# Six merge units per period at fixed slots, the merge bank copied out by ScalarE

### What is the reference?

```python
for _ in range(DEPTH):
    h = rmsnorm(x, g_mix)
    z = h @ w_in                              # q | k | v | f | gate_a | gate_f
    ...
    o = diff_attention(q, k, v, lam)          # 6 heads, two maps each: a = p1 - lam * p2
    o = rmsnorm(o, g_subln) * (1.0 - LAMBDA_INIT)         # the head norm
    branch_a = o.reshape(b, s, ATTN_V_WIDTH) @ w_attn_branch
    fm = fourier_mix(f).reshape(b, s, FOURIER_WIDTH)
    branch_f = fm @ w_four_branch
    merged = gate_a * branch_a + gate_f * branch_f
    x = x + merged @ w_out
    h2 = rmsnorm(x, g_ffn)
    x = x + (jax.nn.silu(h2 @ w_gate) * (h2 @ w_up)) @ w_down
return rmsnorm(x, g_final)
```

### What was edited?

Units start at slots 0, 4, 8, 14, 20 and 26 of each period, the first at slot 14 of period 7, so all 96 units of three blocks lie in the loop. ScalarE copies each part out of the bank (`take`) to one of two pairs of float32 tiles; the bank is free when the copy ends, and VectorE gates or adds from the tiles. The second pair is made of xr[2] and q2b. The head norm's sum of squares and its root move from slots 23 and 24 to 6 and 7, its scaling from 27 to 10. The logs, the ratio and the combines move one slot or so later. Up to 9 products may be filled into a slot, where it was 7. Loads get later slots where a buffer would not be free.

```diff
     for tb in range(3):
-        begin = 32 * (6 * tb + 7) + 29
+        begin = 32 * (6 * tb + 7) + 12
+        at = [32 * p + x for p in range(24 + 1) for x in (0, 4, 8, 14, 20, 26) if 32 * p + x >= begin]
         for u in range(32):
-            t = begin + 6 * u
-            if t >= 764:
-                t = 768 + 5 * (u - (764 - begin + 5) // 6)
-            if t < 796:
-                start[tb * 32 + u] = t
+            start[tb * 32 + u] = at[u]
...
             ready = 4 * min(8, (g - 9) // 3 + 1)
+            if s < 6:
+                ready = min(ready, (32 * (g - 8) + 25) // 26)
             due = 32 if last else max(0, 4 * ((g - 13) // 3 + 1))
             here = []
-            while i < 32 and (i < due or (i < ready and load + 2 <= 7)):
+            while i < 32 and (i < due or (i < ready and load + 2 <= 9)):
...
     def evicted7(n, kind):
+        if n < n_mid:
+            return taken.when(kind, n)
...
+    raw = [(M1, M2), (xr[2], q2b)]
...
-            if t == 4 and s >= 2:
+            if t == 4:
+                w.wait_ge(*lned.when(s, 0))
+            elif t == 0 and s >= 2:
                 w.wait_ge(*root.when('ln', s - 2))
-            elif t == 4:
-                w.wait_ge(*lned.when(s, 0))
             elif t == 0 and s > 0:
...
             w.wait_ge(*sqd.when(s))
-            if s < n_steps - 2:
-                w.wait_ge(*lned.when(s + 2, 0))
+            if s < n_steps - 1:
+                w.wait_ge(*lned.when(s + 1, 1))
             else:
-                w.wait_ge(*lned.when(n_steps - 1, 1))
-                if s == n_steps - 1:
-                    w.wait_ge(*root.when('ln', s - 1))
+                w.wait_ge(*root.when('ln', s - 1))
...
-                if x == 1 and p > 0:
+                if x == 2 and p > 0:
                     ones_product(p - 1, 6)
-                if x == 2 and p > 0:
+                if x == 3 and p > 0:
                     ones_product(p - 1, 7)
-                if x == 23 and p >= 2:
+                if x == 6 and p >= 2:
                     sum_squares(p - 2)
...
+        def take(n, kind):
+            tb, _, dc = unit_kind(n)
+            w.wait_ge(*product.when(kind, n))
+            if kind == 'o':
+                w.wait_ge(*(resid.when(n - 2) if dc > 1 else merged.when('m', tb * 32 + 15)))
+                dst = (M1, M2)[dc % 2]
+            else:
+                if dc > 1:
+                    w.wait_ge(*merged.when('m', n - 2))
+                elif tb > 0:
+                    w.wait_ge(*ssq.when(tb - 1, 0, 15))
+                    for i in range(3):
+                        w.wait_ge(*x2_out[i].when(tb * 16 - 3 + (i - tb * 16) % 3))
+                dst = raw[dc % 2][kind == 'f']
+            e.copy(out=dst[:], in_=pb[7][:]).then_inc(*taken.mark(kind, n))
...
-        squares = {start[n] + 4: n for n in start if n % 32 >= 16}
+        squares = {start[n] + 5: n for n in start if n % 32 >= 16}
+        takes = {}
+        for n, t in start.items():
+            if n % 32 < 16:
+                takes[t + 1], takes[t + 3] = (n, 'a'), (n, 'f')
+            else:
+                takes[t + 2] = (n, 'o')
...
+                if t in takes:
+                    take(*takes[t])
...
-                if x == 3 and p > 0:
+                if x == 4 and p > 0:
                     log_sum(p - 1, 1)
-                if x == 4 and p > 0:
+                if x == 5 and p > 0:
                     ratio_of(p - 1)
-                if x == 6 and p > 0:
+                if x == 7 and p >= 2:
+                    rms(p - 2)
+                if x == 9 and p > 0:
...
-                if x == 24 and p >= 2:
-                    rms(p - 2)
...
+            one = raw[dc % 2][0] if n < n_mid else M1
             w.wait_ge(*gate_in[c % 2].when(c))
-            w.wait_ge(*product.when('a', n))
-            if c > 0:
-                w.wait_ge(*merged.when('m', n - 1 if dc else n - 17))
-            e.tensor_tensor(out=M1[:], in0=bank[:], in1=gates[c % 2][:, 0, :], op=ALU.mult).then_inc(*merged.mark('a', n))
+            w.wait_ge(*(taken if n < n_mid else product).when('a', n))
+            if n >= n_mid:
+                w.wait_ge(*(merged.when('m', n - 1) if dc > 0 else resid.when(95)))
+            e.tensor_tensor(out=one[:], in0=one[:] if n < n_mid else bank[:], in1=gates[c % 2][:, 0, :], op=ALU.mult).then_inc(*merged.mark('a', n))
...
+            one, two = raw[dc % 2] if n < n_mid else (M1, M2)
             w.wait_ge(*gate_in[c % 2].when(c))
-            w.wait_ge(*product.when('f', n))
-            e.tensor_tensor(out=M2[:], in0=bank[:], in1=gates[c % 2][:, 1, :], op=ALU.mult).then_inc(*merged.mark('f', n))
+            w.wait_ge(*(taken if n < n_mid else product).when('f', n))
+            e.tensor_tensor(out=two[:], in0=two[:] if n < n_mid else bank[:], in1=gates[c % 2][:, 1, :], op=ALU.mult).then_inc(*merged.mark('f', n))
...
+            w.wait_ge(*(taken if n < n_mid else product).when('o', n))
             w.wait_ge(*xr_in[m % 3].when(m))
-            e.tensor_tensor(out=xr[m % 3][:], in0=bank[:], in1=xr[m % 3][:], op=ALU.add).then_inc(*resid.mark(n))
+            src = (M1, M2)[dc % 2] if n < n_mid else bank
+            e.tensor_tensor(out=xr[m % 3][:], in0=src[:], in1=xr[m % 3][:], op=ALU.add).then_inc(*resid.mark(n))
...
-                first[t + 2], second[t + 4] = n, n
+                first[t + 3], second[t + 5] = n, n
             else:
-                outs[t + 3], sums[t + 5] = n, n
+                outs[t + 4], sums[t + 7] = n, n
...
-                if x >= 4 and x % 3 == 1 and x <= 25 and p > 0:
-                    combine_maps(p - 1, (x - 4) // 3)
+                if x >= 5 and x % 3 == 2 and x <= 26 and p > 0:
+                    combine_maps(p - 1, (x - 5) // 3)
...
-                if x == 27 and p >= 2:
+                if x == 10 and p >= 2:
                     normalise(p - 2)
...
-                g_at.setdefault(t - 7, []).append(tb * 16 + dc)
+                g_at.setdefault(max(t - 7, start[n - 2] + 6) if dc > 1 else t - 7, []).append(tb * 16 + dc)
                 if dc == 0:
                     y_at[t - 5] = tb
             else:
-                x_at.setdefault(t - 7, []).append(tb * 16 + dc)
-                s_at.setdefault(t + 5, []).append(tb * 16 + dc)
+                x_at.setdefault(max(t - 7, start[n - 3] + 9) if dc > 2 else t - 7, []).append(tb * 16 + dc)
+                s_at.setdefault(t + 6, []).append(tb * 16 + dc)
```

More of the change, by code:

```diff
@@ L974, in mixing_stage @@
     product = sig("m_product")
+    taken = sig("taken")
     merged = sig("merged")
@@ L1410, in gate_four @@
                 w.wait_ge(*product.when('o', tb * 32 - 1))
-            e.tensor_tensor(out=mT[:, dc, :], in0=M1[:], in1=M2[:], op=ALU.add).then_inc(*merged.mark('m', n))
+            e.tensor_tensor(out=mT[:, dc, :], in0=one[:], in1=two[:], op=ALU.add).then_inc(*merged.mark('m', n))
         def residual(n, bank):
@@ L1415, in residual @@
             m = tb * 16 + dc
-            w.wait_ge(*product.when('o', n))
+            w.wait_ge(*(taken if n < n_mid else product).when('o', n))
             w.wait_ge(*xr_in[m % 3].when(m))
-            e.tensor_tensor(out=xr[m % 3][:], in0=bank[:], in1=xr[m % 3][:], op=ALU.add).then_inc(*resid.mark(n))
+            src = (M1, M2)[dc % 2] if n < n_mid else bank
+            e.tensor_tensor(out=xr[m % 3][:], in0=src[:], in1=xr[m % 3][:], op=ALU.add).then_inc(*resid.mark(n))
         def square_sum(n):
@@ L1611, in load_x @@
                 w.wait_ge(*sq_done.when(old // 16, 0, old % 16))
+            if m % 3 == 2 and m < 48:
+                w.wait_ge(*merged.when('m', tb * 32 + 15))
             e.dma_start(out=xr[m % 3][:], in_=g.xT[dc, tb // 2, :, tb % 2 * 512:tb % 2 * 512 + 512]).then_inc(*xr_in[m % 3].mark(m))
```

### What does the profiler show before the change?

One profiled execution on the slowest core, in us unless ns is written; L12 is line 12 of the kernel. 1 busy time (PEld: TensorE's weight loads), 2 busy tenths in 40 slices (PEclk: granted clock), 3 DMA queues, 4 the chain that ended last, 5 costly groups with the idle time before them and its releaser, 6 DMA issues.

```text
span 4766.2 us, 60413 instructions; the slowest of 8 cores (4751.1 to 4766.2 us)
## 1 busy us (share of the span) xinstructions
PE 4384.3 (92%) x19568; PEld 1913.3 (40%) x19568; DVE 2664.2 (56%) x3771; ACT 1451.3 (30%) x1844; POOL 320.2 (7%) x556
## 2 busy tenths in 40 slices
PE   5889999999898888898899897899999999999997
PEld 1334444444343333343343333344444444444443
DVE  3866434233623768777777765566662247776212
ACT  3112333211114776566566540111110011111000
POOL 0000000000000010000000001000000000000000
PEclk8999999999999999999999998999999999999998
DMA  7866545487763885455455446755555666665454
GB/s 208 171 138 123 121 110 120 95 188 158 149 166 102 152 158 158 141 170 168 144 171 167 145 156 220 175 89 89 89 87 137 162 146 125 130 132 100 89 107 132
DMA packets 314080, 665.70 MB, mean 140 GB/s; under 512 B 41009, under 2 KB 116785, under 8 KB 313266
## 3 DMA queue, kind: packets, MB, share of 16 engines
q0 software_dynamic: 68992, 260.08, 32.1%
q1 hardware_dynamic: 184114, 343.03, 23.8%
q10 hardware_dynamic: 60672, 58.74, 4.0%
HBM read 808.48 MB, written 111.15 MB: 193 GB/s over the span
## 4 chain that ended last, share of the span: by engine, by line
PE 77%; DVE 10%; issue 5%; DMA 4%; ACT 2%; SPq 1%; DVEq 0%; ACTq 0%; POOL 0%; POOLq 0%
PE ps L1812 22%; PE ps L362 13%; PE ps L1836 13%; PE ps L402 7%; PE ps L1127 6%; PE ps L1089 5%; PE ps L1102 3%; PE ps L1154 3%; PE ps L1137 2%; DMA x_scr<-c_xr 2%; PE ps L380 1%; DVE c_p L1368 1%; PE ps L1066 1%; PE ps L1146 1%; DVE c_ga L1352 1%
## 5 line engine op out<-in xcount | busy, mean ns | idle before, releaser
L1243 ACT ACTIVATE c_p<-ps 128x1024 bf16<-128x1024 f32 x768 | 774.1, 1024 | 412.0 <-PE ps L1089 351.3
L1812 PE MATMUL ps<-e_h,e_c 128*128 128x512 bf16 x3520 | 776.8, 380 | 7.2 <-DVE e_c L1895 6.6
L362 PE MATMUL ps<-b_h,b_c 128*128 128x512 bf16 x2720 | 618.4, 385 | 63.3 <-ACT b_tx L523 57.1
L1836 PE MATMUL ps<-e_a,e_w 128*128 128x512 bf16 x2816 | 608.1, 379 | 0.0
L1089 PE MATMUL ps<-c_q,c_k 128*128 128x512 bf16 x1536 | 467.8, 391 | 63.8 <-ACT c_p L1243 61.3
L1812 PEld LDWEIGHTS ps<-e_h,e_c 128*128 128x128 bf16 x3520 | 344.6, 98 | 425.4 <-issue 12.2
L362 PEld LDWEIGHTS ps<-b_h,b_c 128*128 128x128 bf16 x2720 | 268.1, 99 | 400.1 <-issue 92.5
L1836 PEld LDWEIGHTS ps<-e_a,e_w 128*128 128x128 bf16 x2816 | 275.6, 98 | 332.2
L1127 PE MATMUL ps<-c_p,c_v 128*128 128x512 bf16 x1536 | 400.1, 386 | 1.7 <-DVE c_p L1370 1.7
L1812 PE MATMUL ps<-e_h,e_w 128*128 128x512 bf16 x1408 | 320.3, 381 | 14.8 <-DVE c_xr L1418 14.4
L1089 PEld LDWEIGHTS ps<-c_q,c_k 128*128 128x128 bf16 x1536 | 141.9, 99 | 292.6 <-issue 155.4
(11 more groups left out here) (159 smaller groups left out, 4200.7 us busy)
## 6 DMA issues: line engine op xcount, KB each, us to landing
e_w<-w_gu POOLq DMA_DIRECT2D x176, 512.0 KB, 6.9
b_x<-xT SPq DMA_DIRECT2D x110, 512.0 KB, 7.5
b_w<-w_z POOLq DMA_DIRECT2D x100, 512.0 KB, 9.7
c_v<-v_scr SPq DMA_DIRECT2D x192, 256.0 KB, 3.7
c_w<-w_scr SPq DMA_DIRECT2D x92, 512.0 KB, 4.2
e_w<-w_dn POOLq DMA_DIRECT2D x64, 512.0 KB, 7.1
b_w<-w_v POOLq DMA_DIRECT2D x48, 512.0 KB, 9.7
c_k<-k_scr SPq DMA_DIRECT2D x96, 192.0 KB, 4.5
```

Source lines behind the costliest of these rows:

```text
L362: ins = e.matmul(pb[use % 6][:], lhsT=lhs(k), rhs=hop[HOP[P]][:, c, k, :], start=first and k == 0, stop=k == 7, skip_group_check=True)
L1243: e.activation(out=pg[place[s][n]][:, c2:c2 + 2, :], in_=psc[x % 2][:, :, :], func=AF.Exp, scale=scale).then_inc(*exped.mark(s, x))
L1812: ins = e.matmul(bank((hf, ff, b))[:], lhsT=lhs[:, k, :], rhs=h_ops[:, c, k, :], start=first and k == 0, stop=k == 7, skip_group_check=True)
L1836: ins = e.matmul(bank(('d', hf, dc, j))[:], lhsT=wslot(key)[:, ff % 16, :], rhs=aT[:, ff, j * 512:(j + 1) * 512], start=ff == 0, stop=ff = ...
```

### How long did it take before?

| | us |
|---|---|
| median of 3 runs | 4775.62 (4768.66 to 5305.66) |
| profiled execution | 4768.03, slowest core's span 4766.2 |
| TensorE busy | 4384.3 (92%) |
| VectorE busy | 2664.2 (56%) |
| ScalarE busy | 1451.3 (30%) |
| merge stretch, periods 7 to 24 | about 1830 to 2860 |
| tail | about 2860 to 3065 |
| ScalarE, one exponent 128x1024, mean | 1.024 |
| ScalarE, one log out of a bank, 128x512, mean in 2180 to 2540 | 0.592 |
| VectorE, one multiply of a combine and its add, mean | 1.218 and 1.225 |

### Did it help?

Faster: a run takes 1.7% less time than it did.

The changed kernel takes 4696.43 us, median of 10 runs, against 4775.85 us, median of 10, for the kernel before: ratio 0.9833, 95% interval 0.9814 to 0.9852, so about 79 us less. Forecast were 4725 us in a range of 4685 to 4770. The two profiled executions, 4768.03 and 4699.14 us, lie 69 us apart.

A forecast was written before the change was run, and what follows sets the result against it. The prediction took TensorE to set the time, so only its idle time could go: 40 + 15 - 8 = 47 us in the loop plus 3 us in the tail, 50 us in all, so about 4725 us, range 4685 to 4770.

The forecast's parts named there:

- Where the change acts TensorE sets the time, so only its idle time can go.: From 1830 to 2860 us: TensorE, busy 327.94 of 360 us, sets the time; only its 95.7 us of waits can go.
- The bank's waits: Merge stretch: TensorE's waits until VectorE has gated or added out of the one merge bank; 40 of 44.7 us go.
- Exponent waits halved: Early slots of the merge stretch: scores wait 30.0 us for ScalarE's exponents; half, 15 us, is won back.
- 8 us of new waits on VectorE: Loop: values newly wait 8 us for VectorE, whose queue gets three units beside combines of 2.44 us.
- The sum for the loop: Loop: 40 us of bank waits plus 15 of exponent waits less 8 of new waits, 47 us gained.
- The tail: After the loop: four output products leave, their 14 us of TensorE work stays, about 10 us of waits stand; 3 us gained.
- The rival: Slots 5 to 26: VectorE falls behind, values wait some 4 us in each of 18 periods, 72 us; 4800 us; no chance given.

### Why was the prediction right in direction and range, and where its sizes missed?

The main cause of the gain is that two things were done together: ScalarE copies the one merge bank out at once, and the work was laid out anew in slots that a held bank would not have allowed. The copies alone, in the old slots, gave 19 us; the new slots alone, with VectorE still working out of the bank, gave nothing measurable (ratio 0.9989, interval 0.9969 to 1.0008); together they gave 79 us. In six steady periods: 355.8 us before, 348.9 to 352.0 with the copies alone (four cores), 355.7 with the slots alone, 335.5 with both. "Slots" stands for a bundle, and its parts were taken back one at a time with the copies kept: units spread evenly over the period cost 16 us, the last four output units back in the tail 19, the head norm back at its late slots (which moves three units out too) 23, at most 7 products in a slot in place of 9 some 25. Each alone moved TensorE's waits from one engine's row to another's: with the copies alone the bank's 39.8 us fell to 2.5 while exponents, row sums and the norm rose from 78.7 to 115.3; with the slots alone exponents fell from 52.7 to 19.8 and the bank rose from 40.4 to 69.0. More than a third of the gain of both together, 26 of 67 us on core 4, is busy time: TensorE did the same products faster, at a higher granted clock.

- **"Where the change acts TensorE sets the time, so only its idle time can go."** This step failed. Over the whole kernel core 4 took 67.1 us less, 40.8 by less idle time and 26.3 by less busy time for the same 19177 recorded products (4352.1 to 4325.8), at a higher granted clock. In six steady periods it was 14.9 and 5.4 us, at 0.99 for 0.98. The forecast took TensorE's work as fixed and had no term for the clock.
- **The bank's waits, 40 us of 44.7 to go.** 32.7 us went (45.3 to 12.6): ScalarE's copy stands behind exponents in its queue, and TensorE waits for it, up to 1.1 us at a time. A 0.585 us copy is not a free release.
- **Exponent waits halved, 15 us.** 21.0 us went (30.8 to 9.8). The filled early slots did it: with the slots alone this row fell from 52.7 to 19.8 us between 1560 and 2800 us, and with ScalarE's copies on top it stood at 25.4.
- **8 us of new waits on VectorE.** The engine was right, the place and size were not: values wait 3.1 us, but row sums wait 24.0 us where they waited 7.8, since the halved adds stand in VectorE's queue behind combines and gates. Together 19 us.
- **Not counted: the head norm.** Its products no longer stand between two row sums on one bank, and 12.0 us of waits on its root and on the log went. With the norm put back at its late slots, six periods took 2.6 us more.
- **The sum for the loop, 47 us of waits,** came to 32.7 + 21.0 + 12.0 - 16.2 - 3.1 = 46.4 us. Several misses cancelled; the nearness is luck as much as method. The forecast also let each term go by itself, and that is wrong: with the copies alone 37 us of bank waits vanished and 37 us appeared elsewhere. It held only because the change did both.
- **The tail, 3 us.** This was sized too small by the most. With only the last four output units put back into the tail the kernel took 4715.2 us, 19 more. The forecast took their 14 us of TensorE work as staying, saw only three waits after it, and left 10 us of them standing. But as filling of the last period that work is nearly free: there values wait for VectorE's combines, 9.3 us without the four units and 1.6 with them; and the waits ahead of the tail's first attention product fell from 15.1 to 4.8 us.
- **The rival: VectorE falls behind, 4 us in every period, 4800 us.** It does fall behind, by 24.0 + 3.1 us of waits in 17 periods, 1.6 us each; not enough to turn the sum.

For core 4 the waits of the loop (46.4), those ahead of the tail (10.3) and the busy time (26.3) make 83 us, where the forecast had 47, 3 and nothing. Idle time elsewhere grew by 15.9 us, 11.0 of it behind the tail's first attention product, which leaves the measured 67. So a forecast of 4725 us met 4696 inside its range: the loop's term was near by cancelling misses, and the term for TensorE's busy time was missing.

VectorE gained nothing by reading from a tile: a gate took 0.686 us out of the bank and 0.688 us out of SBUF. The Trainium skill, "VectorE: DVE Perf Modes", section "Why PSUM operands drop a tier", has float32 at the base rate with a PSUM operand, and its table in "The perf-mode tier table" has float32 `tensor_tensor` at the same rate from SBUF; the trace agrees. Its section "Rules for kernel authors" advises the copy to SBUF "if you'll do many ops". Here one operation follows each copy, and the copy paid because the bank was what TensorE waited for.

### What carries over to other kernels?

When an engine that works its queue in order waits at one place, look at what stands next in its order before you book the wait as a gain: with the bank freed alone, nearly the whole wait came back in other rows, and only a new layout of the work that uses the freedom turned it into time. Emptying a shared bank early, by an engine that has slack, was worth a copy here even with a single operation behind it, once the layout was tightened too. Work that fills the last period before a tail of waits was almost free, so count its place and not its busy time. And look at the granted clock on both sides: here 40.8 us less idle time came with 26.3 us less busy time.

### What did the runs show of the hardware that was not expected?

At nearly the same idle time TensorE's granted clock differed with how that time was cut. Six steady periods on core 5, first of the changed kernel, then of the same kernel with its units spread evenly over the period (slots 0, 5, 10, 16, 21, 26 for 0, 4, 8, 14, 20, 26):

```profile
1938.70:2274.30 335.60, 316.94 (x1438) 138.50 (x1437) 258.57 (x284) 243.46 (x293) 13.56 (x12) 0.99 0.56 170
1944.00:2285.00 341.00, 321.66 (x1438) 140.28 (x1436) 260.76 (x284) 243.73 (x293) 12.21 (x12) 0.97 0.57 167
```

The waits of TensorE add up to 18.5 us in the first and 19.2 in the second, and the products are the same in number, but they took 4.7 us more; all eight cores show it. What differs is the longest waits: one of 2 us or more in the first, six in the second (2.9, 2.6, 2.3, 2.0, 2.9 and 2.6 us on core 4). Stretches around the last four of the six, on core 4:

```profile
2053.00:2058.00 5.00, 4.34 (x13) 1.65 (x14) 4.90 (x6) 1.98 (x4) 0.00 (x0) 0.66 0.46 141
2111.00:2116.00 5.00, 3.95 (x11) 1.49 (x12) 4.79 (x6) 2.45 (x4) 0.00 (x0) 0.66 0.68 200
2162.00:2170.00 8.00, 5.52 (x14) 1.96 (x14) 7.69 (x10) 3.57 (x5) 0.00 (x0) 0.57 0.57 188
2220.00:2225.00 5.00, 3.94 (x11) 1.53 (x12) 4.79 (x6) 1.91 (x3) 0.00 (x0) 0.66 0.41 143
```

Around the first two of the six (1936 to 1943 and 1994 to 2001 us) the granted clock stayed at 1.00, so not every such wait lowers it. In the changed kernel the only such wait, 2.9 us, has 0.79 around it (2168 to 2176 us), and the rest of the six periods 1.00. With the head norm put back late, six periods hold 21.2 us of waits on core 4, more than either, but none over 1.9 us, and the clock was 1.00. With the copies alone (core 0) it was 0.79 in 2058 to 2066 and in 2232 to 2240 us, where no wait was over 1.3 us but several stood close together, so length is not all of it. That long single waits lower the clock, more than the same time in short ones, is the reading that fits the first three kernels; no run changed the length of the waits alone. The Trainium skill, "TensorE: Matmul & The Clock Gate", section "What's actually happening", says that "the default state is throttled, and activity releases the throttle"; means between the levels of 1.2 and 2.4 GHz, such as the 0.57 and 0.66 around pauses, agree with it.

From its first attention product to the last addition of the residual the tail took the same time, 166.6 us before and 167.7 after, though TensorE's longest wait for a residual there was 16.7 us before and 34.0 after. The chain of work that ended last there goes through stores of the residual (42% of it before, 43% after) and loads of gates (14% in both). The change gained nothing in that stretch; it let it begin 70 us earlier.
